# Last key tile of retention scores packed as one full weight tile, with two reordered spots around it

### What does this kernel compute?

```python
proj = h @ w_in                                  # q, k, v and the gate g
q, k = rotary(q, pos), rotary(k, pos) * 256 ** -0.5
s = einsum("id,jd->ij", q, k) * gamma ** abs(i - j)   # 272 x 272 scores with decay
o = s @ v                                        # 272 x 512
o = (o - mean(o)) * rsqrt(var(o) + 1e-6)         # group norm of the head
y = silu(g) * o                                  # all heads side by side
m = y @ w_out
...
```

### What does the change do?

The 32 last keys get a weight tile of their own in an unused part of `v_lo`: 32 columns with the high part of the keys (a copy on ACT), 32 with the low part (a subtraction on DVE), 64 of zeros (set once by GpSimd). Two matmuls for each half of the features replace three. The scores of high and low keys come out on different rows; DVE multiplies each by the decay, the low ones into rows 96 to 127 of `s_hi`. To meet them, ACT writes the high values of the last keys a further time, into rows 96 to 127 of `v_hi` (`v_copy`), and TensorE waits for that (`v_again`) ahead of the product of values and scores, whose last matmul now has 128 rows. In the first head the weight splits around this copy come in another order.

```diff
-KEY_TILES = [slice(0, P), slice(P, 2 * P), slice(T - P, T)]
+KEY_TILES = [slice(0, P), slice(P, 2 * P)]
...
+        R_HI, R_LO, R_KEY = 32, 64, 96
+        last_keys = v_lo[:, 2, 0:2 * P].rearrange("p (x l a) -> p x l a", x=2, l=4)
...
                 qk_high(0)
                 qk_high(1)
+                act.activation(last_keys[:, :, 0, :], rotq[:, 2:4, T - EDGE:T], ACTF.Copy).then_inc(last_hi, 1)
...
-                prep(c + 4, 0)
-
                 if h:
+                    prep(c + 4, 0)
                     estimate(HEAD_BANKS[h][0] + 3, 0, gn_up, h, ESTIMATE[("head", h - 1)])
                 act.wait_ge(s_dec, h + 1)
                 act.activation(s_hi[:, 0:2, :], sT[:, 0:2, :], ACTF.Copy)
                 act.activation(s_hi[R_LO:R_LO + EDGE, 2, :], sT[0:EDGE, 2, :], ACTF.Copy)
                 act.activation(s_hi[0:EDGE, 2, :], sT[0:EDGE, 2, :], ACTF.Copy).then_inc(shi_made, 1)
+
+                def v_copy():
+                    act.activation(v_hi4[R_KEY:R_KEY + EDGE, 2], vs[2][0:EDGE], ACTF.Identity,
+                                   bias=vsum[0:EDGE, 2, 1:2]).then_inc(v_again, 1)
+
+                if h == 0:
+                    prep(c + 4, 0)
+                    prep(c + 4, 1)
+                    v_copy()
+                    prep(c + 4, 2)
                 act.wait_ge(g_out, h + 1)
                 act.activation(gT, gT, ACTF.Silu, scale=-0.5 * UNSCALE).then_inc(g_silu, 1)
                 if h:
                     head_y(h - 1)
-                prep(c + 4, 1)
+                    v_copy()
+                    prep(c + 4, 1)
                 if h == HEADS - 1:
                     head_squares(h)
-                prep(c + 4, 2)
+                if h:
+                    prep(c + 4, 2)
                 prep(c + 4, 3)
...
                 qk_low(0)
                 qk_low(1)
+                dve.tensor_tensor(last_keys[:, :, 1, :], rotq[:, 2:4, T - EDGE:T], qk_hi[:, 2:4, T - EDGE:T],
+                                  ALU.subtract).then_inc(last_lo, 1)
...
-                for n, key in enumerate(KEY_TILES):
-                    row, m = (P - EDGE, EDGE) if n == 2 else (0, P)
-                    last = dve.tensor_tensor(sT[0:m, n, :], ps[row:row + m, A + n, 0:T],
-                                             decay_sb[row:row + m, h, 2 * P - key.start:2 * P - key.start + T], ALU.mult)
+                for n, m, first_key in ((0, P, 0), (1, P, P), (2, EDGE, T - EDGE)):
+                    last = dve.tensor_tensor(sT[0:m, n, :], ps[0:m, A + n, 0:T],
+                                             decay_sb[0:m, h, 2 * P - first_key:2 * P - first_key + T], ALU.mult)
                 last.then_inc(s_dec, 1)
+                dve.tensor_tensor(s_hi[R_KEY:P, 2, :], ps[EDGE:2 * EDGE, A + 2, 0:T],
+                                  decay_sb[EDGE:2 * EDGE, h, 2 * P - T + 2 * EDGE:2 * P + 2 * EDGE], ALU.mult)
                 if h:
                     rsqrt(rs, A + 3, 0, ESTIMATE[("head", h - 1)])
...
                 if h + 1 < HEADS:
                     prep(c + 4, 1)
+                    prep(c + 4, 2)
                     if h == 0:
                         v_evict(h + 1)
-                    prep(c + 4, 2)
...
+            pool.memset(last_keys[:, :, 2:4, :], 0.0).then_inc(last_set, 1)
...
                 for k in range(2):
                     pe.wait_ge(qklo_made, 2 * h + k + 1)
                     for n, key in enumerate(KEY_TILES):
-                        mm = three(ps[:, A + n, 0:T], qk_hi[:, 2 + k, key], qk_lo[:, 2 + k, key],
+                        three(ps[:, A + n, 0:T], qk_hi[:, 2 + k, key], qk_lo[:, 2 + k, key],
                                    qk_hi[:, k, :], qk_lo[:, k, :], k == 0, k == 1)
+                pe.wait_ge(last_set, 1)
+                pe.wait_ge(last_hi, h + 1)
+                pe.wait_ge(last_lo, h + 1)
+                for k in range(2):
+                    both = last_keys[:, k].rearrange("p l a -> p (l a)")
+                    pe.matmul(ps[:, A + 2, 0:T], both, qk_hi[:, k, :], start=k == 0, stop=False)
+                    mm = pe.matmul(ps[:, A + 2, 0:T], both, qk_lo[:, k, :], start=False, stop=k == 1)
                 mm.then_inc(s_up, 1)
...
                 pe.wait_ge(vlo_made, h + 1)
+                pe.wait_ge(v_again, h + 1)
                 pe.wait_ge(slo_made, h + 1)
...
-                    mm = pe.matmul(ps[:, A + e, 0:T], v_hi[0:R_LO + EDGE, 2, col], s_hi[0:R_LO + EDGE, 2, :],
+                    mm = pe.matmul(ps[:, A + e, 0:T], v_hi[:, 2, col], s_hi[:, 2, :],
                                    start=False, stop=True)
```

More of the change, by code:

```diff
@@ L231, in halves @@
             return v.rearrange("p (g x) t -> p x g t", x=2)[:, x]
-        R_HI, R_LO = 32, 64
+        R_HI, R_LO, R_KEY = 32, 64, 96
+        last_keys = v_lo[:, 2, 0:2 * P].rearrange("p (x l a) -> p x l a", x=2, l=4)
         off = 0
@@ L378, in build @@
         vlo_made = sem("vlo_made")
+        v_again = sem("v_again")
+        last_hi = sem("last_hi")
+        last_lo = sem("last_lo")
+        last_set = sem("last_set")
         g_out = sem("g_out")
```

### What does the profiler show before the change?

How to read it: one execution, slowest core, us unless ns; L and a number is a source line. 1 busy time by engine, 2 the same in 40 slices (tenths; PEclk the granted TensorE clock), 3 DMA queues, 4 the chain that set the end, 5 groups by cost and what they waited for, 6 DMA issues and landing times.

```text
span 700.4 us, 15910 instructions
## 1 busy us (share of the span) xinstructions
PE 692.7 (99%) x6482; PEld 582.2 (83%) x6482; DVE 615.1 (88%) x836; ACT 518.3 (74%) x836; POOL 22.5 (3%) x25
## 2 busy tenths in 40 slices
PE   9999999999999999999999999999999999999996
PEld 7888888888999888888889998888788888885454
DVE  7979887978889899988998989999999999999543
ACT  7486766766575988877788677999788888887431
POOL 0001010100100000000003000000000000000000
PEclk9999999999999999999999999999999999999999
DMA  9965646453581455555589941110445656666821
GB/s 343 319 254 147 249 143 252 135 187 135 189 335 58 145 189 214 198 183 184 204 331 375 357 170 62 62 61 1 181 169 193 240 198 222 202 218 212 260 40 61
DMA packets 48636, 134.44 MB, mean 192 GB/s; under 512 B 30785, under 2 KB 31297, under 8 KB 33345
## 3 DMA queue, kind: packets, MB, share of 16 engines
q1 hardware_dynamic: 48288, 133.33, 54.4%
q10 hardware_dynamic: 288, 0.31, 0.1%
HBM read 129.17 MB, written 1.05 MB: 186 GB/s over the span
## 4 chain that ended last, share of the span: by engine, by line
PE 94%; DVE 5%; issue 1%; ACT 0%; DVEq 0%
PE ps L1694 24%; PE ps L1696 24%; PE ps L1695 24%; PE ps L2146 3%; PE ps L2145 3%; PE ps L2144 3%; PE ps L1741 1%; PE ps L1737 1%; PE ps L1736 1%; PE ps L1835 1%; PE ps L1828 1%; PE ps L1830 1%; PE ps L2084 1%; PE ps L1762 1%; PE ps L1767 1%; PE ps L1922 1%
## 5 line engine op out<-in xcount | busy, mean ns | idle before, releaser
L1694 PE MATMUL ps<-a_hi,w_hi 128*128 128x272 f16 (+1 forms) x1000 | 276.9, 277 | 0.0
L1696 PE MATMUL ps<-a_hi,w_lo 128*128 128x272 f16 (+1 forms) x1000 | 276.9, 277 | 0.0
L1695 PE MATMUL ps<-a_lo,w_hi 128*128 128x272 f16 (+1 forms) x1000 | 276.9, 277 | 0.0
L1015 DVE SCALAR_TENSOR_TENSOR w_lo<-stage,w_hi 128x1024 f16<-128x1024 f32 x205 | 248.2, 1240 | 23.3 <-ACT w_hi L550 22.7
L550 ACT ACTIVATE w_hi<-stage 128x1024 f16<-128x1024 f32 x205 | 208.0, 1047 | 53.3 <-PE ps L1696 21.5
L1696 PEld LDWEIGHTS ps<-a_hi,w_lo 128*128 128x128 f16 x1000 | 97.8, 98 | 16.0
L1695 PEld LDWEIGHTS ps<-a_lo,w_hi 128*128 128x128 f16 x1000 | 97.8, 98 | 15.9
L1694 PEld LDWEIGHTS ps<-a_hi,w_hi 128*128 128x128 f16 x1000 | 97.8, 98 | 15.9
L1694 PE MATMUL ps<-y_hi,w_hi 128*128 128x272 f16 (+3 forms) x496 | 106.1, 242 | 0.0
L1695 PE MATMUL ps<-y_lo,w_hi 128*128 128x272 f16 (+3 forms) x496 | 106.1, 242 | 0.0
L1696 PE MATMUL ps<-y_hi,w_lo 128*128 128x272 f16 (+3 forms) x496 | 106.0, 242 | 0.0
(11 more groups left out here) (286 smaller groups left out, 1077.0 us busy)
## 6 DMA issues: line engine op xcount, KB each, us to landing
stage<-in_chunks SPq DMA_DIRECT2D x118, 1024.0 KB
work<-work SPq DMA_DIRECT2D x96, 32.0 KB, 2.0
stage<-in_chunks SPq DMA_DIRECT2D x6, 256.0 KB
decay_all<-in_decay SPq DMA_DIRECT2D x1, 1056.0 KB, 11.5
out<-sq SPq DMA_DIRECT2D x4, 256.0 KB, 2.0
hT<-in_tokens SPq DMA_DIRECT2D x3, 272.0 KB, 5.4
stage<-in_chunks SPq DMA_DIRECT2D x1, 512.0 KB
mT<-in_gains SPq DMA_DIRECT2D x1, 512.0 KB, 7.5
```

The lines of the kernel that those rows point to most:

```text
L1015: dve.scalar_tensor_tensor(out=part(1, c, q), in0=flat(stage, c, q), scalar=W_SCALE, in1=part(0, c, q), op0=ALU.mult, op1=ALU.subtract).th ...
L1694: pe.matmul(o, w_h, x_h, start=start, stop=False)
L1695: pe.matmul(o, w_h, x_l, start=False, stop=False)
L1696: return pe.matmul(o, w_l, x_h, start=False, stop=stop)
```

### How long did it take before?

| what | value |
|---|---|
| median of 3 executions (lowest to highest) | 701.64 us (701.6 to 701.76) |
| profiled execution: time, span in the profile | 702.21 us, 700.4 us |
| PE (TensorE matmul) busy | 692.7 us, 99% of the span |
| PEld (weight load) busy | 582.2 us, 83% |
| DVE (VectorE) busy | 615.1 us, 88% |
| ACT (ScalarE) busy | 518.3 us, 74% |
| POOL (GpSimd) busy | 22.5 us, 3% |
| chain that ended last, by engine | PE 94%, DVE 5%, issue 1% |

### What did the forecast say?

The prediction took TensorE to bound the kernel where the change acts. A new wait of 2.1 us less 0.92 us saved made 1.2 us more, 702.8 us, with a range of 701.3 to 703.5.

### What happened to the run time?

New time over old: 1.0032, so close to no change.

The changed kernel takes 704.02 us (median of 8 executions, 703.81 to 704.35), the kernel before 701.62 us (701.48 to 701.76): a ratio of 1.0032 with a 95% interval of 1.0024 to 1.0041. It is 2.40 us slower, a third of a per cent.

A forecast was written before the change was run, and what follows sets the result against it.

The forecast's parts named there:

- TensorE's stream has no gaps in the four heads: In all four heads TensorE's matmuls follow without a gap, so 8 fewer at 0.116 us each save 0.92 us in full.
- TensorE stands for the copy for some 2.1 us: In head 3 the values product, due at 165.16, waits until 167.25 for ACT's copy, some 2.1 us.
- in heads 1 and 2 the copy costs nothing: In heads 1 and 2 a whole chunk precedes the values product, so the copy comes over 3 us early, without cost.
- DVE's added decay product would bring `head_y` 0.2 us later in head 3: In head 3 one more decay product of 0.42 us, partly in DVE's idle 0.24, makes ACT's `head_y` 0.2 us later.
- a slow restart of TensorE or a second wait behind the long stand: After TensorE's stall in head 3, a slow restart or a second wait would raise the time to 703.5 us.

### Why was the prediction right in its direction and too small?

The forecast was 702.8 us, 1.2 more than before, and 704.02 came, 2.40 more. The main cause of the outcome is one operation of 0.72 us: the additional copy of the last values on ACT, put behind `head_y` (ACT's high part of the output of the head before) in heads 1 to 3. It makes TensorE stand for 2.15 us in head 3 and for 0.47 and 0.48 us in heads 1 and 2, against 0.92 us that the packed key tile saves. Shown by runs: with the copy moved to other places on ACT and nothing else altered, the kernel took 700.69 us, 1.04 below the kernel before; with the copy and its wait alone added to the kernel before it took 704.62, 2.89 above it.

- That TensorE's stream has no gaps in the four heads, so that saved matmuls count in full: right. Eight matmuls of 0.116 us were put at 0.92 us; once no gap was left the kernel was 1.04 us faster.
- That in head 3, where only half a chunk of weight matmuls lies between scores and values product, TensorE stands for the copy for some 2.1 us: right. The copy was expected to end near 167.2 and ended at 166.84, TensorE came to it at 164.78 us, 0.4 earlier than in the profile before, so both ends moved alike and the gap is 2.15 us. With the copy of head 3 alone moved ahead of ACT's wait for the decayed scores the kernel took 701.79 us instead of 704.02.
- That in heads 1 and 2 the copy costs nothing because it comes over 3 us before TensorE needs it: this step failed. The copy was indeed early enough for the wait on it (in head 1 it ended at 88.03, and the values product began at 91.53). What the step left out is the work that stands behind the copy on ACT. The copy pushes ACT's weight splits back (the weights of a coming chunk are made into a high part on ACT, then a low part on DVE); DVE takes up its halves of these splits in the same order, waits 1.86 us for ACT instead of 0.99, and comes later to the transposes of the next head's values, which TensorE must have before its next chunk. From the start of a head's scores the transposes ended 0.76 us later than before (16.63 us after it instead of 15.87), close to the copy's 0.72, and TensorE arrived 0.25 us earlier, mostly by its own saving. The transposes had been only 0.60 us early, so in head 1 they came 0.41 us late, and TensorE started 0.06 us after them: it stood for 0.47 us there, and for 0.48 in head 2. These 0.95 us, put at nothing in the forecast, are most of what it lacked. With the copy moved behind two more splits in heads 1 and 2 alone, both gaps were gone and the kernel took 702.93 us.
- That DVE's added decay product would bring `head_y` 0.2 us later in head 3: it came 0.12 us later, counted from the moment at which TensorE was ready for the values product (0.20 us after it instead of 0.08). The 0.09 us from the copy's end to TensorE's start, which the forecast left out, made up for the difference. DVE's added work is no cause of its own: with all of it in place and the copy moved, no gap is left.
- That upward a slow restart of TensorE or a second wait behind the long stand would bring 703.5 us: neither came. TensorE's starts were 0.12 us apart at once, and the two waits that the forecast lacked lie ahead of head 3.

The Trainium skill, in "PSUM — Partial Sum Buffer" under "Engine vs sequencer instructions", says that the queues of ScalarE, VectorE and GpSimdE are strictly first in, first out. The trace agrees: in head 1 the copy ran from 87.31 to 88.03 us, and the splits behind it began at 88.05, where in the kernel before they followed `head_y` directly. The Trainium skill, in "Perfetto Trace Analysis" under "Optimization Strategy", has one find the gaps on the engine that counts and which instruction releases each. Here that names the transposes for the two short gaps (0.47 and 0.48 us); one more step back, DVE's wait of 1.86 us, leads to the copy.

The three gaps less the saving make 2.18 us of the 2.40 measured. Within the two profiles that is all: from the start of head 0's scores (40.02 and 39.64 us) to the end of the span (700.4 and 702.2 us) the changed kernel is some 2.1 us longer. The further 0.2 us between the medians is not assigned: in 23 further executions the kernel before alone ranged from 701.38 to 702.28 us.

### What carries over to other kernels?

An operation added to an engine with slack has two prices: whether its own result is in time, and by how much all that stands behind it in that engine's queue, and behind that on the engines that follow it, comes later. Before adding one, look for the tightest handover downstream (here transposes that were 0.60 us early) and compare it with the operation's length; then put the operation where the engine waits anyway, or behind the work whose result others need first. A chain that repeats (heads 0 to 3) has to be costed at each repetition: the same copy cost nothing in head 0, 0.47 and 0.48 us through the transposes in heads 1 and 2, and 2.15 us through the wait on it in head 3.

### What was not expected of the hardware?

A copy of 32 rows of 512 elements on ACT took 0.72 us, and one of 128 rows 0.71 us (at 77.86 us in the kernel before): a quarter of the rows saved no time.

After standing for 2.15 us TensorE went on at its full pace at once: starts at 166.93, 167.05 and 167.16 us, 0.12 apart as before the gap, with a granted clock of 1.00 from 167 to 170 us.

The first 17 matmuls of an execution start 0.23 us apart (from 1.07 to 4.68 us in the kernel before), twice the later 0.12, and the moment at which they quicken differs between executions: the third group of the first chunk started at 6.79 us in the profile of the kernel before and at 6.42 in that of the changed kernel, a part that the change does not touch, and at 6.07 to 6.33 in the other four profiles. The profile prints a granted clock of 1.00 for this stretch too, so the pace has to be read from the starts. Two single profiles can differ by 0.4 us for that reason alone, so times in them are best compared from the start of the same head.
